# Weight sums of the down phases on GpSimd, with another order of loads, panels and evictions

## What was changed

1. `s2_sum` moves from the class of VectorE to that of GpSimd, with the same operands: 112 instructions in the whole program.
2. The first pair: a part of its fourth product (part 22, the `w1` half) is accumulated in bank 7 within the loop over panels, in place of 4 constant matmuls per step; its `w3` half goes to bank 0 right after the loop. Sums and evictions of VectorE stand in another order.
3. The first four panels of `w_ada` for later are loaded by a step of the generator of their own, ahead of the up phase, and their matmuls start at the end of pair 2 instead of in the middle of pair 1.
4. In down phases over 5 pairs, the fourth quad's weights have a place of their own and are loaded along with the third's; they waited for the first quad's products before.
5. In down phases, the first two evictions come ahead of the sums, and the step beside product 7 comes after product 1 of the next quad. The last of the norm's squares for blocks 2 and 3 (`c2`) move into the first step of `next_half`.

```diff
-    def first_mm(self, p, part, j, f, blk, ba, bb):
-        for q, b in enumerate((ba, bb)):
+    def first_mm(self, p, part, j, f, blk, banks):
+        for q, b in enumerate(banks):
+            if b is None:
+                continue
...
-            ins = self.tt(o, c.w2q(d, "A21"), c.w2q(d, "A22"), ALU.add)
+            ins = self.h.tensor_tensor(out=o, in0=c.w2q(d, "A21"), in1=c.w2q(d, "A22"), op=ALU.add)
...
-        self.then_inc(ins, "dve_sum", ("S2", key, "S%d" % j))
+        self.then_inc(ins, "pool_sum", ("S2", key, "S%d" % j))
...
-            if j:
-                u.constant_mm(4)
             for part, f, blk, ba, bb in first:
-                u.first_mm(p0, part, j, f, blk, ba, bb)
-            for e in ((1,) if j < 2 else (2, 3, 4)):
+                u.first_mm(p0, part, j, f, blk, (ba, bb))
+            u.first_mm(p0, 22, j, 1, 1, (7,))
+            for e in (1,) if j < 2 else (2, 3, 4) if j == 2 else ():
                 u.t_sum(0, 0, t, e, j % 2, None)
+        for j in range(4):
+            u.first_mm(p0, 22, j, 1, 1, (None, 0))
         p1 = self.up_of(0, 0, 0, 1, t)
-        for j in (1, 2):
-            u.s_sum(p1, j, ("stats", 1))
-        for part, f, blk, ba, bb in first:
-            self.first_evict(p0, part, ba, bb)
-        for j in range(4):
-            u.first_mm(p0, 22, j, 1, 1, 0, 2)
+        self.first_evict(p0, *first[0][::3], first[0][4])
+        self.first_evict(p0, *first[1][::3], first[1][4])
+        u.s_sum(p1, 1, ("stats", 1))
+        self.first_evict(p0, *first[2][::3], first[2][4])
+        u.t_sum(0, 0, t, 2, 1, None)
+        u.s_sum(p1, 2, ("stats", 1))
+        u.t_sum(0, 0, t, 3, 1, None)
+        self.first_evict(p0, 22, 7, 0)
+        u.t_sum(0, 0, t, 4, 1, None)
         for j in (3, 4):
             u.s_sum(p1, j, ("stats", 1))
-        self.first_evict(p0, 22, 0, 2)
...
-        self.pace = [self.of(a, 0, 0), self.of(a, 1, 0), self.of(a, 1, 0), self.of(a, 1, 1), self.of(a, 1, 1)]
+        next(a)
+        self.pace = [self.of(a, 0, 0), self.of(a, 0, 0), self.of(a, 0, 1), self.of(a, 1, 1), self.of(a, 1, 1)]
...
-        if ms[0] == 5:
-            yield True
+        yield True
...
-        raw = (w[0], w[1], self.raws[(n - 3) % 3], w[0])[q]
+        raw = (w[0], w[1], self.raws[(n - 3) % 3], w[0] if ph else self.mp.g + 5 * G_TILE + 2 * KB)[q]
...
-                    u.load_w2q(self.quad_of(l, hf, ph, 2, t), ("prod", key, 4, 1))
+                    for q in range(2, 4 - ph):
+                        u.load_w2q(self.quad_of(l, hf, ph, q, t), ("prod", key, 4, 1))
...
+        u.prod2(qs[0], 5)
+        self.evict_d(qs[0], 5)
+        u.prod2(qs[0], 6)
+        self.evict_d(qs[0], 6)
         self.sum(2)
-        for j in (5, 6, 2):
-            u.prod2(qs[0], j)
-            self.evict_d(qs[0], j)
+        u.prod2(qs[0], 2)
+        self.evict_d(qs[0], 2)
...
-            self.evict_d(d, 7)
+            self.evict_d(d, 7, False)
             self.sum(2)
             if e:
                 self.down_p1(e)
+            self.beside(d, 7)
...
-            if q == 0:
+            if q == 0 and ph:
                 u.load_w2q(qs[3], ("prod2", d[:4], 4))
```

More of the change, by code:

```diff
@@ L1075, in load_col, with s2_sum @@
         self.load(c.bf(off, 1024), c.wada_d[2 * panel_index(m, k // 2) + k % 2], "c%d" % off, ("adac", m, k))
+    def s2_sum(self, d, j, before):
+        c = self.chip
+        key = d[:4]
+        self.wait_ge(("w2q",) + key, before, ("S2", key, "S%d" % (j // 2)) if j in (2, 4) else None)
+        o = c.s2q(d, j)
+        if j == 1:
+            ins = self.h.tensor_tensor(out=o, in0=c.w2q(d, "A21"), in1=c.w2q(d, "A22"), op=ALU.add)
+        elif j == 2:
+            ins = self.h.tensor_tensor(out=o, in0=c.s2q(d, 1), in1=c.w2q(d, "A11"), op=ALU.subtract)
+        elif j == 3:
+            ins = self.h.tensor_tensor(out=o, in0=c.w2q(d, "A11"), in1=c.w2q(d, "A21"), op=ALU.subtract)
+        else:
+            ins = self.h.tensor_tensor(out=o, in0=c.w2q(d, "A12"), in1=c.s2q(d, 2), op=ALU.subtract)
+        self.then_inc(ins, "pool_sum", ("S2", key, "S%d" % j))
     def load_w13(self, p, *after):
@@ L1326, in ffn1 @@
                     u.h_at[(kc, blk)] = ("h", blk, kc)
-            if j:
-                u.constant_mm(4)
             for part, f, blk, ba, bb in first:
-                u.first_mm(p0, part, j, f, blk, ba, bb)
-            for e in ((1,) if j < 2 else (2, 3, 4)):
+                u.first_mm(p0, part, j, f, blk, (ba, bb))
+            u.first_mm(p0, 22, j, 1, 1, (7,))
+            for e in (1,) if j < 2 else (2, 3, 4) if j == 2 else ():
                 u.t_sum(0, 0, t, e, j % 2, None)
+        for j in range(4):
+            u.first_mm(p0, 22, j, 1, 1, (None, 0))
         p1 = self.up_of(0, 0, 0, 1, t)
-        for j in (1, 2):
-            u.s_sum(p1, j, ("stats", 1))
-        for part, f, blk, ba, bb in first:
-            self.first_evict(p0, part, ba, bb)
-        for j in range(4):
-            u.first_mm(p0, 22, j, 1, 1, 0, 2)
+        self.first_evict(p0, *first[0][::3], first[0][4])
[7 more added lines that the diff above has]
+        u.t_sum(0, 0, t, 4, 1, None)
         for j in (3, 4):
             u.s_sum(p1, j, ("stats", 1))
-        self.first_evict(p0, 22, 0, 2)
         for j in (3, 1, 2, 4):
             u.g_sum(p0, j)
-        self.y_by = [("silu", p0[:3], 22), ("silu", p0[:3], 21)]
+        self.y_by = [("gate", p0[:3], 22), ("silu", p0[:3], 21)]
         u.load_small()
@@ L1355, in ffn1 @@
         c3, c2 = self.half_squares(2, 3, 7, 198 * KB, ("stats", 1)), self.half_squares(3, 2, 6, 198 * KB, ("stats", 2))
-        self.pace = [self.of(a, 1, 1), self.of(a, 1, 1), self.of(c3, 1, 1), self.of(c3, 1, 1), ((c3, c2), (c2,)), ((c2,), (c2, c2))]
+        self.pace = [self.of(a, 1, 1), ((a,), (c3,)), self.of(c3, 1, 1), self.of(c3, 1, 1), self.of(c2, 1, 1), self.of(c2, 1, 1)]
         last = self.up_phase(0, 0, 1, t)
         self.nid = 8
-        self.later(None, self.next_half(0, {2: 3, 3: 2}, (2, 3), (3, 2), (6, 7), last, GM1, 0, lambda kc: (("gm1", kc // 2), ("mod", 0, kc // 2))))
+        self.later(None, self.next_half(0, {2: 3, 3: 2}, (2, 3), (3, 2), (6, 7), last, GM1, 0, lambda kc: (("gm1", kc // 2), ("mod", 0, kc // 2)), c2))
         self.slow = None
@@ L1384, in ffn1 @@
         gmm = lambda kc: (("der", 4), ("mod", 3, kc // 2))
-        self.later(None, self.next_half(0, {0: 4, 1: 5}, (0, 1), (5,), (7,), last, GMM, 3, gmm, False))
+        self.later(None, self.next_half(0, {0: 4, 1: 5}, (0, 1), (5,), (7,), last, GMM, 3, gmm, (), False))
         self.last_squares = {2: 6, 3: 7}
@@ L1678, in ffn2 @@
         last = self.up_phase(1, 0, 1, (2, 3))
-        self.later(None, self.next_half(1, nids, (0, 1), (nids[0], nids[1]), (6, 7), last, GM2, 6, lambda kc: (("der", 7), ("mod", 6, kc // 2))))
+        self.later(None, self.next_half(1, nids, (0, 1), (nids[0], nids[1]), (6, 7), last, GM2, 6, lambda kc: (("der", 7), ("mod", 6, kc // 2)), ()))
         self.slow = None
@@ L1685, in ffn2 @@
         spare = MAP2.g + 5 * G_TILE
-        u.rs[fin[0]], u.rs[fin[1]] = spare + 3 * KB, spare + 5 * KB
+        u.rs[fin[0]], u.rs[fin[1]] = spare, 198 * KB
         a, b = self.half_squares(fin[0], 2, 6, spare, ("prod2", (1, 0, 1, 3), 4)), self.half_squares(fin[1], 3, 7, spare, ("stats", fin[0]))
@@ L1736, in t_sums, with next_half @@
                 yield True
-    def next_half(self, l, nids, t, roots, banks, last, gm, sh, mod, sums=True):
+    def next_half(self, l, nids, t, roots, banks, last, gm, sh, mod, squares, sums=True):
         u = self.u
+        for _ in squares:
+            pass
         for e, nid in enumerate(roots):
@@ L1878, in gate, with evict_d @@
         self.sil_by[s] = ("gate", p[:3], part)
-    def evict_d(self, d, j):
+    def evict_d(self, d, j, more=True):
         u = self.u
@@ L1887, in evict_d, with beside @@
             u.square(self.last_squares[blk], blk, dd, ("prod", self.last_up, 4, 1))
+        if more:
+            self.beside(d, j)
+    def beside(self, d, j):
         if self.slow is None:
@@ L1953, in down_phase @@
         self.sfree[qs[3].s], self.sfree[qs[2].s] = ("prod2", qs[3][:4], 3), ("prod2", qs[2][:4], 3)
-        self.w_free = [(("prod2", d[:4], 4),), (("prod2", qs[1][:4], 4),)]
+        self.w_free = [(("prod2", qs[3 if ph else 0][:4], 4),), (("prod2", qs[1][:4], 4),)]
         self.last_of = dict(self.last_squares)
```

## The program it belongs to

```python
def swiglu(h, w1, w3, w2):
    return (jax.nn.silu(h @ w1) * (h @ w3)) @ w2

# block(x, mods, ...), D_MODEL = 1024, D_FF = 2816; mods = (silu(c) @ w_ada + b_ada), 9 x 1024
m = lambda i: mods[:, i, None, :]
h = rmsnorm(x, norm_ffn1) * (1.0 + m(1)) + m(0)
x = x + 0.5 * m(2) * swiglu(h, w1_ffn1, w3_ffn1, w2_ffn1)
...
x = x + m(5) * mix
h = rmsnorm(x, norm_ffn2) * (1.0 + m(7)) + m(6)
x = x + 0.5 * m(8) * swiglu(h, w1_ffn2, w3_ffn2, w2_ffn2)
```

## Baseline

| | before |
| --- | --- |
| time, median of 3 | 1218.49 us (1218.28 to 1219.46) |
| profiled execution | 1218.69 us |
| its span, slowest core | 1217.1 us (cores 1207.6 to 1217.1) |
| TensorE busy | 1131.7 us, 93% |
| VectorE busy | 855.0 us, 70% |
| ScalarE busy | 575.3 us, 47% |
| GpSimd busy | 165.9 us, 14% |
| chain that ended last: TensorE, VectorE, DMA | 77%, 7%, 6% |

### One profiled run, no edit

How to read it: one execution, slowest core, us unless ns; L and a number is a source line. 1 busy time by engine, 2 the same in 40 slices (tenths; PEclk the granted TensorE clock), 3 DMA queues, 4 the chain that set the end, 5 groups by cost and what they waited for, 6 DMA issues and landing times.

```text
span 1217.1 us, 20141 instructions; the slowest of 8 cores (1207.6 to 1217.1 us)
## 1 busy us (share of the span) xinstructions
PE 1131.7 (93%) x6212; PEld 526.9 (43%) x6212; DVE 855.0 (70%) x1433; ACT 575.3 (47%) x986; POOL 165.9 (14%) x278
## 2 busy tenths in 40 slices
PE   3659989989999999999999999999999899999996
PEld 0324434434444444444444444444444344444445
DVE  3437757788777678687468776678778887787735
ACT  5224215654542545587656546453144546524433
POOL 3012000000111100033425331100000000001100
PEclk9879989999999999999999999999999999999998
DMA  9989948635998792302223436064364416447803
GB/s 214 165 131 148 182 98 166 120 61 159 152 174 137 119 191 68 64 1 36 58 48 58 118 70 139 1 113 87 61 121 79 78 36 126 78 99 142 162 1 140
DMA packets 39415, 127.82 MB, mean 105 GB/s; under 512 B 3984, under 2 KB 10640, under 8 KB 31248
## 3 DMA queue, kind: packets, MB, share of 16 engines
q0 software_dynamic: 26496, 100.90, 48.4%
q1 hardware_dynamic: 12816, 25.63, 6.2%
HBM read 208.54 MB, written 14.68 MB: 183 GB/s over the span
## 4 chain that ended last, share of the span: by engine, by line
PE 77%; DVE 7%; DMA 6%; issue 5%; ACT 3%; POOL 1%; DVEq 0%; ACTq 0%; POOLq 0%
PE ps L271 77%; DVE sb_arena L769 4%; DMA sb_arena<-w_ffn 4%; DVE sb_arena L766 2%; ACT sb_arena L582 2%; DMA sb_arena<-w2q_ffn 1%; ACT ps L582 1%; DMA sb_arena<-w_ada 1%; POOL sb_arena L1053 1%; PE ps L461 0%; DVEq L230 0%; ACT L582 0%; POOL sb_arena L1145 0%; ACTq L230 0%; DVEq L1995 0%
## 5 line engine op out<-in xcount | busy, mean ns | idle before, releaser
L271 PE MATMUL ps<-sb_arena 128*128 128x512 bf16 (+3 forms) x5392 | 1080.4, 363 | 43.0 <-DVE sb_arena L766 12.1
L271 PEld LDWEIGHTS ps<-sb_arena 128*128 128x128 bf16 (+1 forms) x5392 | 489.0, 98 | 613.8 <-issue 89.1
L769 DVE TENSOR_TENSOR sb_arena<-sb_arena 128x1024 bf16<-128x1024 bf16 (+5 forms) x582 | 328.0, 593 | 66.5 <-ACT sb_arena L582 38.3
L582 ACT ACTIVATE sb_arena<-ps 128x512 f32<-128x512 f32 (+1 forms) x383 | 220.5, 598 | 192.1 <-PE ps L271 181.9
L582 ACT ACTIVATE ps<-ps 128x512 f32<-128x512 f32 x228 | 132.6, 582 | 265.0 <-PE ps L271 238.7
L769 DVE TENSOR_TENSOR ps<-ps,sb_arena 128x512 f32<-128x512 f32 x172 | 120.0, 699 | 94.1 <-PE ps L271 45.7
L766 DVE SCALAR_TENSOR_TENSOR sb_arena<-ps,sb_der,sb_arena 128x512 f32<-128x512 f32 (+1 forms) x192 | 138.4, 726 | 65.0 <-PE ps L271 49.5
L769 DVE TENSOR_TENSOR sb_arena<-sb_arena,ps 128x512 bf16<-128x512 f32 (+1 forms) x192 | 131.1, 684 | 51.4 <-PE ps L271 41.6
L582 ACT ACTIVATE sb_arena<-sb_arena 128x512 bf16<-128x512 f32 (+4 forms) x193 | 121.1, 659 | 78.6 <-DVE sb_arena L766 55.6
L1053 POOL DMA_DIRECT2D sb_arena<-w_ffn x56 | 30.1, 544 | 537.9 <-PE ps L271 537.5
L582 ACT ACTIVATE sb_arena<-sb_arena,sb_modT,sb_der 128x512 bf16<-128x512 f32 x64 | 51.7, 814 | 54.9 <-DVE sb_arena L769 33.1
(11 more groups left out here) (50 smaller groups left out, 225.3 us busy)
## 6 DMA issues: line engine op xcount, KB each, us to landing
sb_arena<-w_ffn POOLq DMA_DIRECT2D x44, 1024.0 KB, 10.0
sb_arena<-w_ada POOLq DMA_DIRECT2D x36, 512.0 KB, 18.8
sb_arena<-w2q_ffn POOLq DMA_DIRECT2D x16, 640.0 KB, 13.5
sb_arena<-w2q_ffn POOLq DMA_DIRECT2D x12, 768.0 KB, 12.9
sb_arena<-xspill SPq DMA_DIRECT2D x6, 1024.0 KB, 10.6
y<-sb_arena SPq DMA_DIRECT2D x24, 256.0 KB, 5.1
sb_arena<-x POOLq DMA_DIRECT2D x4, 1024.0 KB, 13.5
sb_arena<-x SPq DMA_DIRECT2D x4, 1024.0 KB, 12.6
```

Source lines behind the costliest of these rows:

```text
L271: return self.h.matmul(out, lhsT, rhs, start=start, stop=stop, skip_group_check=onto)
L582: return self.h.activation(out=out, in_=in_, func=func, **kw)
L769: return self.h.tensor_tensor(out=out, in0=in0, in1=in1, op=op)
```

## On the chip

Slower: a run takes 0.68% more time than it did.

| | before | after |
| --- | --- | --- |
| median of 4 runs | 1218.97 us | 1227.33 us (1226.35 to 1228.06) |
| ratio | | 1.0068, 95% interval 1.0051 to 1.0086 |
| span of the profiled execution, slowest core | 1217.1 us (core 1) | 1224.8 us (core 3) |
| VectorE busy, on core 3 of both | 855.2 us | 870.5 us |
| GpSimd busy, on core 3 of both | 166.0 us | 344.5 us |

The change made the kernel 0.7% slower; 1187 us was forecast. VectorE lost 112 instructions and was busy 15 us longer. Some executions of a program show a lower granted clock on one die and take longer; the comparisons here leave them out.

What follows compares the result with a forecast made beforehand. The prediction took TensorE, busy 93% of the span, to bound the kernel, with gain only from its waits: 1218.5 - 20 (start) - 11 (down phases) = 1187 us, range 1175 to 1204 with 8 chances in 10.

Steps and rivals of the forecast that it cites:

- The start: First pair to first down phase: fewer TensorE waits for evictions, a panel and the fourth quad's weights; 20 us of some 22.
- saturated DMA: At the start: DMA is saturated up to about 160 us, so some gain may return as a wait for a later load.
- The down phases: TensorE's waits for evictions (12.1 us) and copies (10.4 us) shrink as sums leave VectorE and work is reordered; half, 11 us.
- should arrive in time: Down phases: four GpSimd sums make 8.8 us, a quad takes about 9, and buffers give nearly two quads' time.
- The contrary case: GpSimd and VectorE hamper each other; sums over 5 us, 28 quads each wait 2 us or more; about 1245 us; slower 0.07.

## Afterwards

### Why the prediction was wrong

The kernel was forecast to become faster, 1187 us, and became 0.7% slower, 1227 us.

**The main cause.** The sums of down weights on GpSimd hold VectorE up. While such a sum runs (1.4 to 2.1 us), an instruction of VectorE that reads two operands from SBUF stands: the 28 sums of 128x512 bfloat16 that ran beside one took 1618 ns, the other 124 took 424, while 78 evictions that read PSUM and ran beside one kept their 746 ns. With the sums alone put back on VectorE the kernel took 1185.8 us, so moving them cost 41.6 us. On one core, 31.9 us of it are longer waits of TensorE, for evictions, copies and sums that VectorE delivers late, and 9.7 us are matmuls that kept TensorE busy longer, 6.4 of them in one stretch, where TensorE had stood up to 4.45 us at a time and its granted clock was 0.90 in place of 1.00. A run in which GpSimd made as many sums for nothing, while VectorE made the real ones, took 1278.0 us: the cost needs no product that waits for GpSimd. With each sum on GpSimd cut into three shorter instructions the kernel took 1206.2 us: about half of the cost was gone.

**The start: right.** It was counted at 20 us, for half of the first pair's fourth part inside the panel loop, a panel multiplied later and the fourth quad's weights loaded early. By the third quad of the first down phase the changed kernel was 21.5 us ahead, and 24.3 with the sums on VectorE. The fear that saturated DMA would give some of it back did not come true.

**The down phases: the reason wrong.** 11 us were counted for a VectorE that has 55 us less to do and for the new order. The sums on GpSimd raised TensorE's waits for evictions and copies from 22.5 to 29.1 us. With the sums on VectorE, so with no relief at all, these waits fell to 15.5 us, and core 3 gained 1216.3 - 1183.6 = 32.7 us, of which 32.7 - 24.3 = 8.4 fell behind the start. That this is near the 11 forecast is luck: the relief had no part in it. The new order and the earlier loads brought it, and no run takes these two apart.

**The step that failed** is that the sums of down weights, moved to GpSimd, "should arrive in time", taken as the whole price of the move. It asked only when a sum is done. That part held: a 768-wide sum took 1.63 to 2.09 us (2.2 were estimated), and no product of the changed kernel waits for one. It did not ask what a sum does to VectorE meanwhile, and so put at nothing a cost that measured 41.6 us. VectorE was expected 55 us lighter and was busy 15.3 us longer than before (870.5 against 855.2), because its 128x512 bfloat16 sums took 644 ns in the mean in place of 424 and its 128x512 float32 instructions with both operands in SBUF 896 in place of 684.

**The contrary case** named the right pair of engines but the wrong victim: it wanted sums of over 5 us and quads that wait for them, and got a chance of 0.07. GpSimd was little slowed; VectorE was. The profile before did show this, in the mixer, where GpSimd makes products beside VectorE. The price of a sum on GpSimd was taken from that very group of products, but not what happens beside them. On core 1 of the kernel before (start us, us, engine, line, operation, count):

```profile
629.19 1.35 POOL L1145 TENSOR_TENSOR sb_arena<-sb_arena 128x512 bf16<-128x512 f32 x1 [3.51 <-ACT sb_arena L582]
629.51 1.57 DVE L769 TENSOR_TENSOR sb_arena<-sb_arena 128x512 bf16<-128x512 f32 x1
635.98 0.69 DVE L769 TENSOR_TENSOR sb_arena<-sb_arena 128x512 bf16<-128x512 f32 x1 [0.17 <-DVE sb_arena L766]
```

An instruction of VectorE of one operation and shape takes 1.57 us beside GpSimd's product, whose end comes 0.54 us before its own, and 0.69 us with GpSimd idle.

The Trainium skill, "SBUF — State Buffer", section "Who interferes with whom", states the rule: a VectorE instruction with two SBUF inputs contends with a GpSimd instruction that reads SBUF, and the one that has to wait is blocked for the whole instruction of the other, while one with at most one SBUF input, outside the two-port modes, does not contend. The traces agree: 1618 ns beside a sum of GpSimd and 424 otherwise for the former, 746 and 748 for an eviction with an operand in PSUM.

### What to carry to other kernels

Work moved to an engine with time to spare is not free for the engine that gave it away: look at which operands the neighbours of the moved work have, and in which stretch they stand on the critical chain. If the two engines already run side by side somewhere, compare one shape there with the same shape alone, as in the lines of 1.57 and 0.69 us above. Where VectorE reads two operands from SBUF in a tight stretch, a sum on GpSimd beside it costs more there (66 us stretched here) than the sum saves (55 us). When several changes come together, undo each alone: 34 us of gain were hidden behind 42 us of loss.

### What the runs showed of the hardware

VectorE's instructions with two operands in SBUF and GpSimd's sums take turns by whole instructions, and the one that starts first mostly goes first: on core 1 of the kernel before, six instructions of VectorE that start 0.06 to 0.53 us ahead of a product of GpSimd took 750 to 752 ns, and GpSimd's product ended 1.13 us behind each of them. The section of the Trainium skill named above ("SBUF — State Buffer", "Who interferes with whom") says the same, that issue order decides who blocks. But the start that the profile shows for a sum on GpSimd can be too late to go by. In the changed kernel, an instruction of VectorE shown from 342.57 us, which takes 0.42 us alone, would have been done before the sum of GpSimd that is shown from 343.16; it ended at 344.87, 0.3 us behind that sum. Core 3 has ten cases of an earlier start and a later end than the sum's, with leads of 0.08 to 0.59 us, and in all ten GpSimd's sum came directly behind the issue of a load (here from 342.59 to 343.15). The issue of a load alone held up none: 98 sums and products of VectorE with both operands in SBUF (128x512 and 128x1024) ran beside one and beside no sum of GpSimd, and all took their usual time. Why a sum behind a load takes its turn early is not shown.

In the other direction the loss is small: a 768-wide sum took 1.63 us at best and 2.09 at worst. The best is close to the rate of two-input sums that the Trainium skill, "GPSIMD Engine Reference", section "3.1 Elementwise — side-by-side cycle accounting", gives for float32: 2.6 cycles an element at 1.2 GHz make an estimated 1.66 us for 768 elements.

Behind the wait of 4.45 us at the fourth down phase, TensorE's weight loads follow each other at 451.28, 451.70 and 452.13 us, 0.43 us apart: 512 columns in that time are 1.2 GHz, the lower of the two levels, and the granted clock from 451 to 455 us was 0.50. From the loads at the start of the last pair of the fourth up phase to the mixer (440.08 to 508.46 us) the granted clock was 0.90, against 1.00 in the same work with the sums on VectorE. So this wait cost again behind its end.
